# Layer 0's mixer: pooled products between the tiles of u and v, and an output product that begins behind the last tile

### Which function is being tuned?

```python
def mixer_ab(x, pool_hist, positions, w_in, ln_v_g, ln_v_b, w_s, b_s, w_pool, pool_scale, w_out):
    h = jnp.einsum('ntd,de->nte', x, w_in)
    ua = jax.nn.gelu(h[..., :2 * D_A])
    u = ua[..., :D_A]
    v = layer_norm(ua[..., D_A:], ln_v_g, ln_v_b)
    z = h[..., 2 * D_A:]
    a_out = spatial_gate(u, v, w_s, b_s)
    pooled, new_hist = multi_scale_pool(z, pool_hist, positions)
    n, t, _ = z.shape
    b_out = jnp.einsum('ntgc,gcd->ntgd', pooled.reshape(n, t, B_GROUPS, B_GROUP_DIM), w_pool).reshape(n, t, D_B) * pool_scale
    y = jnp.einsum('nte,ed->ntd', jnp.concatenate([a_out, b_out], axis=-1), w_out)
    return y, v, new_hist
```

### Which lines change?

The pooled product of group g now runs behind uv tile g + 1, in banks 6 and 7, as two halves of 272 columns; ScalarE copies it with its scale back over `pz`, and the split into chunks 4 to 7 is made for one tile of rows at a time from `pz`. Mixing uses one bank, turning another. Out0's first tile runs its first two quarters (chunks 0 to 3) as soon as their operands and the last gelu are there, and its last two behind the first tile's pooled split. The mixing of the last tile and the turning of the last two move behind out0's first and second product. The transposes that return the last rows of z move from behind out0's first product to behind the first uv tile. VectorE makes the low parts of out0's weights ahead of the last tile's norm instead of behind it.

```diff
+        MIX_BANK, POOL_BANK = 4, 6
+
+        def gated_bank(t):
+            return 5 if t < LASTT else POOL_BANK
+
...
-                        row_product(tag, t, rows(t), cols(t), (t + odd(tag)) % 2, name, t == 0, t == LASTT,
-                                    SHORT_FIRST[2:] if tag == "out1" and t < 2 else None)
+                        part = SHORT_FIRST[2:] if tag == "out1" and t < 2 else None
+                        if tag == "out0" and t == 0:
+                            row_product(tag, 0, P, cols(0), 0, name, True, False, (0, 1))
+                            pooled_ready(0)
+                            part = (2, 3)
+                        row_product(tag, t, rows(t), cols(t), (t + odd(tag)) % 2, name, t == 0, t == LASTT, part)
                     if after_tile:
                         after_tile(t)
...
-                if t >= 2:
-                    pe.wait_ge(sig("gated"), t - 1)
+                if t:
+                    pe.wait_ge(sig("gated"), t)
                 for g in range(G4):
                     w = wsT[:, g, :] if t < LASTT else wsS[:, g, :]
-                    mm = pe.matmul(ps[0:m, 4 + t % 2, g * P:(g + 1) * P], w, uv[t % 2][0:m, 512 + g * P:512 + (g + 1) * P],
+                    mm = pe.matmul(ps[0:m, MIX_BANK, g * P:(g + 1) * P], w, uv[t % 2][0:m, 512 + g * P:512 + (g + 1) * P],
                                    start=True, stop=True)
                 mm.then_inc(sig("mixed"), 1)
 
             def gated_columns(t):
                 m = rows(t)
                 pe.wait_ge(sig("gated"), t + 1)
+                if t:
+                    pe.wait_ge(sig("a_lo"), t if t < LASTT else t - 1)
+                for g in range(G4):
+                    mm = pe.transpose(ps[:, gated_bank(t), g * P:g * P + m], uv[t % 2][0:m, g * P:(g + 1) * P], ident[0:m, 0:m])
+                mm.then_inc(sig("a_tr"), 1)
+
+            def pooled_product(g):
+
+                pe.wait_ge(sig("pooled"), g + 1)
+                if g:
+                    pe.wait_ge(sig("b_copied"), past("b_copied") + g)
+                for half in range(2):
+                    mm = pe.matmul(ps[:, POOL_BANK + half, 0:MOVE], wp[:, g, :], pz[:, g, half * MOVE:(half + 1) * MOVE],
+                                   start=True, stop=True)
+                mm.then_inc(sig("b_mm"), 1)
+
+            def last_rows_of_z():
+
+                pe.wait_ge(sig("z_flat"), 1)
+                for g in range(G4):
+                    mm = pe.transpose(ps[0:HIST, POOL_BANK, g * P:(g + 1) * P], zT[:, g, ZW - HIST:ZW], ident[:, :])
+                mm.then_inc(sig("z_back"), 1)
+                for g in range(G4):
+                    mm = pe.transpose(ps[0:NS, POOL_BANK + 1, g * P:(g + 1) * P], flat[:, 0, g, :], ident[:, :])
+                mm.then_inc(sig("z_back"), 1)
+
+            for t in range(TILES):
                 if t >= 2:
-                    pe.wait_ge(sig("a_lo"), t - 1)
-                for g in range(G4):
-                    mm = pe.transpose(ps[:, 6 + t % 2, g * P:g * P + m], uv[t % 2][0:m, g * P:(g + 1) * P], ident[0:m, 0:m])
-                mm.then_inc(sig("a_tr"), 1)
-
-            def pooled_products():
-
-                for g in range(G4):
-                    pe.wait_ge(sig("pooled"), g + 1)
...
-                    bank = 2 * ((g + 1) % 2)
-                    pe.matmul(ps[:, bank, :], wp[:, g, :], pz[:, g, 0:SEQ], start=True, stop=True)
-                    pe.matmul(ps[:, bank + 1, 0:NS], wp[:, g, :], pz[:, g, SEQ:TOK], start=True, stop=True).then_inc(sig("b_mm"), 1)
-
-            for t in range(TILES + 2):
-                if t == TILES:
-                    pooled_products()
-                if t < TILES:
-                    if t >= 2:
-                        pe.wait_ge(sig("uv_gelu"), t - 1)
-                    row_product("uv", t, rows(t), cols(t), t % 2, "wuv", t == 0, t == LASTT)
-                if 1 <= t <= TILES:
+                    pe.wait_ge(sig("uv_gelu"), t - 1)
+                row_product("uv", t, rows(t), cols(t), t % 2, "wuv", t == 0, t == LASTT)
+                if t == 0:
+                    last_rows_of_z()
+                else:
                     mix(t - 1)
+                    if t == 1:
+                        pe.wait_ge(sig("z_back_copied"), 2)
+                    pooled_product(t - 1)
                 if t >= 2:
                     gated_columns(t - 2)
-            def last_rows_of_z(t):
+
+            def rest_of_mix(t):
+
                 if t == 0:
+                    mix(LASTT)
+                    gated_columns(LASTT - 1)
+                elif t == 1:
+                    pe.wait_ge(sig("b_copied"), past("b_copied") + G4)
+                    gated_columns(LASTT)
+                    pe.wait_ge(sig("a_lo"), LASTT)
+                elif t == 2:
                     pe.wait_ge(sig("a_lo"), TILES)
-                    for g in range(G4):
-                        mm = pe.transpose(ps[0:HIST, 4, g * P:(g + 1) * P], zT[:, g, ZW - HIST:ZW], ident[:, :])
-                    mm.then_inc(sig("z_back"), 1)
-                    pe.wait_ge(sig("z_flat"), 1)
-                    for g in range(G4):
-                        mm = pe.transpose(ps[0:NS, 5, g * P:(g + 1) * P], flat[:, 0, g, :], ident[:, :])
-                    mm.then_inc(sig("z_back"), 1)
-                if t == 1:
-                    pe.wait_ge(sig("z_back_copied"), 2)
+
+            def pooled_ready(t):
+                pe.wait_ge(sig("b_hi"), t + 1)
+                pe.wait_ge(sig("b_lo"), t + 1)
 
                     if l == 0:
                         if t == 0:
-                            pe.wait_ge(sig("b_hi"), G4)
-                            pe.wait_ge(sig("b_lo"), G4)
-
+                            pe.wait_ge(sig("uv_gelu"), TILES)
+                        else:
+                            pooled_ready(t)
                         pe.wait_ge(sig("a_hi"), t + 1)
                         pe.wait_ge(sig("a_lo"), t + 1)
...
-            def pooled_hi():
-                act.wait_ge(sig("small_landed0"), 16 * N_SMALL[0])
-                for g in range(G4):
-                    bank = 2 * ((g + 1) % 2)
-                    act.wait_ge(sig("b_mm"), g + 1)
-                    act.activation(xhi[:, G4 + g, 0:SEQ], ps[:, bank, :], ACT.Copy, scale=pool_scale[:, g:g + 1])
-                    act.activation(xhi[:, G4 + g, SEQ:TOK], ps[:, bank + 1, 0:NS], ACT.Copy, scale=pool_scale[:, g:g + 1]).then_inc(sig("b_hi"), 1)
-
-            for t in range(TILES + 2):
-                if t == TILES:
-                    pooled_hi()
...
+            def pooled_copy(g):
+                if g == 0:
+                    act.wait_ge(sig("small_landed0"), 16 * N_SMALL[0])
+                act.wait_ge(sig("b_mm"), g + 1)
+                act.activation(pz[:, g, :].rearrange("p (b n) -> p b n", b=2), ps[:, POOL_BANK:POOL_BANK + 2, 0:MOVE], ACT.Copy,
+                               scale=pool_scale[:, g:g + 1]).then_inc(sig("b_copied"), 1)
+
+            def pooled_hi(t):
+                act.wait_ge(sig("b_copied"), past("b_copied") + G4)
+                act.activation(xhi[:, G4:KC, cols(t)], pz[:, :, cols(t)], ACT.Copy).then_inc(sig("b_hi"), 1)
+
+            def gated_hi(t):
+                act.wait_ge(sig("a_tr"), t + 1)
+                act.activation(xhi[:, 0:G4, cols(t)], ps[:, gated_bank(t), :].rearrange("p (g n) -> p g n", g=G4)[:, :, 0:rows(t)],
+                               ACT.Copy).then_inc(sig("a_hi"), 1)
+
+            for t in range(TILES):
+                if t == LASTT:
+                    for q in range(4):
+                        make_hi(("wout0", q))
+                    pooled_copy(t - 1)
+                    pooled_hi(0)
+                wait_product(act, "uv", t, "wuv")
                 if t >= 2:
-                    tt, m = t - 2, rows(t - 2)
-                    act.wait_ge(sig("a_tr"), tt + 1)
-                    act.activation(xhi[:, 0:G4, cols(tt)], ps[:, 6 + tt % 2, :].rearrange("p (g n) -> p g n", g=G4)[:, :, 0:m],
-                                   ACT.Copy).then_inc(sig("a_hi"), 1)
-            act.wait_ge(sig("z_back"), 1)
-            act.activation(z_tail, ps[0:HIST, 4, :], ACT.Copy).then_inc(sig("z_back_copied"), 1)
-            act.wait_ge(sig("z_back"), 2)
-            act.activation(z_new, ps[0:NS, 5, :], ACT.Copy).then_inc(sig("z_back_copied"), 1)
-            act.wait_ge(sig("z_back_copied"), 2)
-            act.dma_start(o_pool_p[0, 0], z_tail).then_inc(sig("tails_stored"), 16)
-            for b in range(NB):
-                act.dma_start(o_pool_s[0, b, HIST - TS:HIST, :], z_new[b * TS:(b + 1) * TS, :]).then_inc(sig("tails_stored"), 16)
+                    act.wait_ge(sig("a_tr"), t - 1)
+                else:
+                    act.wait_ge(sig("ws_copied"), past("ws_copied") + 1)
+                act.activation(uv[t % 2][0:rows(t), :], pair_flat(t % 2)[0:rows(t), :], ACT.Gelu_apprx_tanh).then_inc(sig("uv_gelu"), 1)
+                if t == 0:
```

(110 more changed lines are left out.)

### Where does the old version spend its time?

One profiled execution on the slowest core, in us unless ns is written; L12 is line 12 of the kernel. 1 busy time (PEld: TensorE's weight loads), 2 busy tenths in 40 slices (PEclk: granted clock), 3 DMA queues, 4 the chain that ended last, 5 costly groups with the idle time before them and its releaser, 6 DMA issues.

```text
span 1763.1 us, 21417 instructions
## 1 busy us (share of the span) xinstructions
PE 1508.2 (86%) x8256; PEld 1209.9 (69%) x8256; DVE 1118.1 (63%) x1354; ACT 703.6 (40%) x632; POOL 263.9 (15%) x322
## 2 busy tenths in 40 slices
PE   6998899889589999997899958997795899999870
PEld 5786679757378777774499947786574788777630
DVE  3435560444678888874479985525265888888627
ACT  3323021330357777671122121224122676777501
POOL 0101010001202112113200101100011122122106
PEclk9999899999889999998989979999896999999985
DMA  8610342183459999996652210205804799999822
GB/s 309 224 50 30 98 140 84 50 335 141 159 204 360 354 346 358 347 352 248 190 167 72 73 52 34 98 25 183 342 23 160 285 356 361 348 346 354 331 96 105
DMA packets 108225, 360.92 MB, mean 205 GB/s; under 512 B 12603, under 2 KB 42331, under 8 KB 91233
## 3 DMA queue, kind: packets, MB, share of 16 engines
q1 hardware_dynamic: 86784, 308.43, 48.3%
q0 software_dynamic: 17808, 47.63, 7.5%
q10 hardware_dynamic: 3553, 3.73, 0.7%
HBM read 343.59 MB, written 33.04 MB: 214 GB/s over the span
## 4 chain that ended last, share of the span: by engine, by line
PE 42%; DVE 25%; DMA 16%; issue 7%; ACT 6%; POOL 2%; ACTq 1%; SPq 0%; DVEq 0%; POOLq 0%
PE ps L583 14%; DMA raw<-in_w_gate_dram 12%; DVE wlo L1792 8%; PE ps L600 7%; PE ps L960 5%; PE ps L1096 3%; DVE xlo L1583 3%; ACT whi L1385 3%; DVE wlo L1580 3%; PE ps L616 2%; DVE arena L2086 2%; PE ps L816 2%; PE ps L838 2%; DVE gb L2086 2%; PE ps L791 1%
## 5 line engine op out<-in xcount | busy, mean ns | idle before, releaser
L1792 DVE TENSOR_TENSOR wlo<-raw,whi 128x2048 fp32r<-128x2048 f32 x192 | 435.6, 2285 | 89.9 <-ACT whi L1385 89.7
L1385 ACT ACTIVATE whi<-raw 128x2048 fp32r<-128x2048 f32 x192 | 367.5, 1916 | 157.0 <-DMA raw<-in_w_down_dram 104.0
L960 PE MATMUL ps<-whi,xhi 128*128 128x512 f32 x768 | 291.4, 406 | 34.1 <-issue 16.8
L960 PE MATMUL ps<-wlo,xhi 128*128 128x512 f32 x768 | 285.6, 399 | 0.0
L960 PE MATMUL ps<-whi,xlo 128*128 128x512 f32 x768 | 284.8, 398 | 0.0
L960 PEld LDWEIGHTS ps<-whi,xhi 128*128 128x128 f32 x768 | 144.2, 191 | 71.5 <-issue 35.5
L1583 DVE TENSOR_TENSOR xlo<-ps,xhi 128x1024 fp32r<-128x1024 f32 (+2 forms) x112 | 109.6, 980 | 98.1 <-ACT xhi L1226 35.5
L960 PEld LDWEIGHTS ps<-wlo,xhi 128*128 128x128 f32 x768 | 146.6, 191 | 34.8
L960 PEld LDWEIGHTS ps<-whi,xlo 128*128 128x128 f32 x768 | 146.8, 191 | 33.0
L583 PE MATMUL ps<-whi,xhi 128*128 128x512 f32 (+1 forms) x464 | 152.6, 411 | 8.8 <-DVE wlo L1580 6.7
L1580 DVE TENSOR_TENSOR wlo<-raw,whi 128x2048 fp32r<-128x2048 f32 x48 | 108.7, 2287 | 63.4 <-ACT whi L1222 63.2
(11 more groups left out here) (337 smaller groups left out, 2166.3 us busy)
## 6 DMA issues: line engine op xcount, KB each, us to landing
raw<-in_w_gate_dram SPq DMA_DIRECT2D x66, 1024.0 KB, 8.5
raw<-in_w_up_dram SPq DMA_DIRECT2D x66, 1024.0 KB, 7.3
raw<-in_w_down_dram SPq DMA_DIRECT2D x66, 1024.0 KB, 7.4
raw<-in_cache_mem_k_dram SPq DMA_DIRECT2D x16, 1024.0 KB, 6.0
raw<-in_cache_mem_v_dram SPq DMA_DIRECT2D x16, 1024.0 KB, 7.9
raw<-in_w_k_dram SPq DMA_DIRECT2D x8, 1024.0 KB, 10.4
raw<-in_w_v_dram SPq DMA_DIRECT2D x8, 1024.0 KB, 10.6
raw<-in_w_q_dram SPq DMA_DIRECT2D x8, 1024.0 KB, 5.2
```

What stands on the lines that cost most here:

```text
L960: mm = pe.matmul(ps[:, bank + half, :], x[:, k, :], w[s][:, at:at + 512], start=(k == 0 and n == 0), stop=(k == 2 * k_unit - 1 and n == 2))
L1385: act.activation(whi[s % RING][:, :], raw[r % RING][:, :], ACT.Copy).then_inc(sig("hi_made"), 1)
L1792: dve.tensor_tensor(wlo[s % RING][:, :], raw[r % RING][:, :], whi[s % RING][:, :].bitcast(F32), ALU.subtract).then_inc(sig("lo_made"), 1)
```

### How long did it take before?

| | us |
|---|---|
| device time, median of 3 runs | 1768.77 (1767.2 to 1770.35) |
| the profiled execution: device time | 1764.86 |
| the profiled execution: span of its records | 1763.1 |
| TensorE busy in the span | 1508.2 (86%) |
| VectorE busy in the span | 1118.1 (63%) |
| ScalarE busy in the span | 703.6 (40%) |

### What was expected?

The chain of waits leaving TensorE before out0 was taken to bound the time. Out0 14.7 us earlier, its product 1 us shorter, 1 us given back: about 15 us off, 1754.5 us predicted, range 1750 to 1763 us.

### Did it help?

Faster: a run takes 0.9% less time than it did.

The kernel with the change took 1751.47 us (median, 1749.89 to 1753.45) against 1768.70 us (1767.2 to 1770.35): a ratio of 0.991, 95% interval 0.9885 to 0.9935, which is 11.5 to 20.3 us less (17.2 us between the medians). The range of the prediction holds it. The profiled execution of the changed kernel took 1752.0 us, its span is 1750.3 us, and TensorE's mean granted clock 0.936.

What follows compares the result with a forecast made beforehand.

Steps and rivals of the forecast that it cites:

- about 15 us in this stage: From uv to the query product: out0 starting earlier, its product shortened, mixing and turns given back, together about 15 us less.
- nothing later that holds the time fixed: Behind out0's products: nothing later was seen that would hold the time fixed, so the saving reaches the end.
- the output product starts: Gap between the last uv product and out0: out0's first product was to start about 14.7 us earlier.
- A pooled product: In the uv stretch: each new pooled product of 544 columns at most 2 us, about 1.2 us at speed.
- the stretch of u and v: Eight transposes and three pooled products added; the last uv product was to end near 166.5 us, against 161.96 before.
- the ScalarE steps behind it: Behind the last uv product: high part 1.91 us, pooled copy and split 1.5 us together, last gelu 1.00 us.
- Mixing and turns between the output products: Mixing and turns put behind out0's first product were to give back about 1 us net.
- the gain of 1 us in the first output product: Out0's first product was to lose perhaps 1 us of its 12.55 us; the next took 11.08 us.
- the way to the slower side: TensorE meets the pause before out0 at lowered clock: two products 11.08 us more each, about 1776 us; slower 0.06.

### Why was the prediction right?

**The main cause.** The change cut the time between the last product of u and v and the first output product from 23.7 us to 4.22 us. Before, the chain of waits in it ran through the last tile's norm, two pooled products, two turns and VectorE's split of the output weights; now it runs through four steps of ScalarE (a high part, a pooled copy, a pooled split, the last gelu). In the stage from the first product of u and v to the query product the profile shows 14.24 us less; the measured time fell by 11.5 to 20.3 us (1768.7 to 1751.5 us, ratio 0.991). The prediction said about 15 us in this stage and nothing later that holds the time fixed, and both held.

**In the profiles the order of work around the last tile did more of it than where the pooled products run.** With the four pooled products put back behind the last tile, and the new order kept, 12.4 us of the 14.24 us remained, or 10.8 us had the first output product run as slowly as in the changed kernel; with the pooled products between the tiles, and the order of before, 7.2 us. The measured times took 10.1 us (6.5 to 13.4) and 7.8 us (3.2 to 12.4) off the kernel before; they fit these shares, but can't tell the two apart. The two overlap (10.8 + 7.2 is more than 14.24), because both shorten the same stretch. The prediction listed the pooled products, the last norm and the low parts side by side and gave none of them a share.

**The two halves of the order belong together.** VectorE does the low parts of the output weights and the last tile's norm one after the other, in the order of its program. With the last tile's mixing and turns put back ahead of the output product, and the low parts left early, the stage lost 9.9 us; with the low parts put back as well it lost only 7.1 us, for the norm that TensorE then asks for first no longer stands behind the low parts (8.9 us of work) and, counted from the first product of u and v, ends 5.1 us earlier. With the low parts alone put back it lost 5.0 us. The measured times have the same order (4.1, 7.8 and 9.2 us below the kernel before), with intervals that overlap.

**The terms of the sum.** Counted from the first product of u and v, the output product starts 15.9 us earlier; 14.7 us was predicted. A pooled product took 0.92 us, not 1.2, so the stretch of u and v grew by 3.6 us (59.2 to 62.9 us) instead of about 4.5; the ScalarE steps behind it took 4.22 us, where 4.5 was predicted. Mixing and turns between the output products cost 1.2 us net (gaps of 1.58 and 1.39 us, against 0.87 us twice before); about 1 us was predicted. The moved transposes of the last rows of z and the output product in two parts were not undone alone; what they did is known only as far as it lies in these terms.

**The one step that failed** is the gain of 1 us in the first output product, which was to lose most of its slow start. It took 12.96 us, against 12.55 us before and 11.08 us for the next. The sum stands, 15.9 - 0.4 - 1.2 = 14.3 us, and in part by luck: the start of the output product gained 1.2 us more than forecast, about as much as this step missed (1.4 us). Stretches of the changed kernel (start and end us, length, busy us and instructions of each engine, granted clock, share of the DMA engines, GB/s):

```profile
162.54:166.76 4.22, 2.24 (x17) 1.79 (x16) 4.22 (x6) 4.11 (x5) 0.00 (x0) 1.00 0.47 141
166.76:172.50 5.74, 5.74 (x18) 4.57 (x19) 5.71 (x7) 0.95 (x2) 0.77 (x2) 0.70 1.07 346
172.50:179.72 7.22, 7.22 (x33) 5.60 (x32) 2.75 (x4) 0.00 (x0) 2.24 (x4) 1.00 0.99 328
```

The granted clock is 1.00 (2.4 GHz) in the short wait and falls behind it, inside the product: from 168.30 to 171.60 us it is 0.50 (1.2 GHz). TensorE's timeline shows the step from 0.63 to about 1.05 us for two matmuls of the same size, and back:

```profile
167.79 0.63 PE L589 MATMUL ps<-wlo,xhi 128*128 128x512 f32 x2
168.25 1.01 PE L589 MATMUL ps<-whi,xhi 128*128 128x512 f32 x2
169.06 1.05 PE L589 MATMUL ps<-whi,xlo 128*128 128x512 f32 x2
...
171.62 0.68 PE L589 MATMUL ps<-whi,xlo 128*128 128x512 f32 x2
```

This is the way to the slower side that the prediction named, a lowered clock behind the pause. It came, but for 3.4 us in place of two whole products, and cost 1.9 us against the 1.5 us that the kernel before paid at the same place.

**Behind the stage** the profiles show no change that goes with the kernels. From the query product to the end of the span they took 1511 to 1521 us: 1513.8 before, 1518.3 with the change, 1511.2 with the pooled products put back. This scatter is why single profiles differ by some us from the medians, and why the shares above are counted within the stage.

### What carries over to other kernels?

Between two products, look for what the second one needs first, and put that at the head of the queue of the engine that makes it; work that belongs to a later tile goes behind the first product, on every engine at once, since moving it on one engine alone can be worse than moving nothing of that half (9.9 us lost in the profile against 7.1 us here). Parts that shorten the same wait are not to be added up: undo each alone, and both together. An independent small product between two large ones cost its length at full clock here (0.92 us); one in the gap of before, at a granted clock of 0.50, took 2.14 us, and the one that the change left in the gap was done while ScalarE made the last high part.

### What did the runs show of the hardware?

- A float32 pooled product of 544 columns took 0.92 us at a granted clock of 1.00. In the kernel before one of the same size took 1.87 us for 512 columns and 0.28 us for 32, at a granted clock of 0.50. At full clock 192 float32r matmuls of 272 columns took 24.00 us, so 544 columns take 0.25 us: float32 cost 3.7 times as much here. The Trainium skill, "FP8 and Floating Point Precision", section "TensorE Precision Notes", says that true float32 takes four passes through the array. The trace comes near that, with 3.7.
- The clock did not follow the length of the wait. With the pooled products put back, 10.39 us passed ahead of the output product with TensorE busy for 5.71 us, and the granted clock stayed at 1.00 (2.4 GHz) in them and in the product, which took 11.37 us:

```profile
159.87:170.26 10.39, 5.71 (x28) 3.82 (x27) 4.97 (x8) 6.26 (x8) 0.00 (x0) 1.00 0.63 202
170.26:181.63 11.37, 11.37 (x49) 9.02 (x50) 7.51 (x8) 0.95 (x2) 3.01 (x6) 1.00 0.69 231
```

  In the changed kernel a stretch of 4.22 us, with TensorE busy for 2.24 us of it, was followed by 5.74 us at a mean of 0.70. This is why the pooled products put back cost 1.84 us at the query product while they delayed the output product by 3.43 us. With one profile of each, whether the difference repeats stays open. Of work that the change leaves alone it didn't repeat: 96 matmuls ahead of u and v, the same in all six kernels, took 22.41 us at a granted clock of 1.00 in four profiles, 23.88 us at 0.93 in that of the changed kernel and 25.12 us at 0.88 in that of the kernel before. The Trainium skill, "TensorE: Matmul & The Clock Gate", section "Part 1: The HAM clock gate", says that the point at which the clock changes differs from run to run of one kernel. No kernel was profiled twice here, but the 96 matmuls agree with it: 22.41 to 25.12 us.
